# Late sums copied a pair earlier, and a scan whose input is kept in SBUF

**Profiler page.** One profiled execution on the slowest core, in us unless ns is written; L12 is line 12 of the kernel. 1 busy time (PEld: TensorE's weight loads), 2 busy tenths in 40 slices (PEclk: granted clock), 3 DMA queues, 4 the chain that ended last, 5 costly groups with the idle time before them and its releaser, 6 DMA issues. The chain is left out here.

```text
span 1632.0 us, 23937 instructions
## 1 busy us (share of the span) xinstructions
PE 1549.7 (95%) x8773; PEld 1203.6 (74%) x8773; DVE 876.4 (54%) x2004; ACT 444.2 (27%) x1107; POOL 279.2 (17%) x359
## 2 busy tenths in 40 slices
PE   7999999989998789999999999989999999999997
PEld 6844566654545378888888888868788888888886
DVE  2322122288883457755556763574166555766514
ACT  3001222278883105333330000144251111100001
POOL 0000210000006211899500002646000000000000
PEclk9999999989999889999999999999999999999998
DMA  6119235130007954364424432161212222322201
GB/s 194 52 52 260 75 113 167 37 104 2 1 1 236 360 141 154 105 220 150 155 107 156 128 103 84 65 246 61 92 63 76 79 103 74 107 78 96 85 26 53
DMA packets 140118, 182.16 MB, mean 112 GB/s; under 512 B 30826, under 2 KB 99250, under 8 KB 138978
## 3 DMA queue, kind: packets, MB, share of 16 engines
q1 hardware_dynamic: 136194, 170.15, 31.9%
q0 software_dynamic: 3808, 10.49, 1.9%
HBM read 163.49 MB, written 29.69 MB: 118 GB/s over the span
## 5 line engine op out<-in xcount | busy, mean ns | idle before, releaser
L291 PE MATMUL psum<-xT,l_w 128*128 128x260 f32 x384 | 88.5, 392 | 4.9 <-PEq L116 3.4
L1633 PE MATMUL psum<-proj_w,xT 128*128 128x512 f32 x192 | 93.1, 620 | 0.0
L939 PE MATMUL psum<-xT,l_w 128*128 128x260 f32 x384 | 89.2, 396 | 2.6 <-PEq L116 2.6
L291 PEld LDWEIGHTS psum<-xT,l_w 128*128 128x128 f32 x384 | 74.8, 195 | 17.8 <-issue 5.2
L939 PEld LDWEIGHTS psum<-xT,l_w 128*128 128x128 f32 x384 | 76.0, 198 | 15.2 <-issue 2.7
L1941 PE MATMUL psum<-cmp_xt,cmp_w 64*128 64x256 f32 (+2 forms) x640 | 80.0, 374 | 2.7 <-issue 0.3
L955 PE MATMUL psum<-l_up_t,l_w_sums 128*128 128x260 f32 x336 | 78.2, 382 | 0.0
L2327 ACT ACTIVATE att_p<-att_p,att_low 128x512 f32<-128x512 f32 (+3 forms) x128 | 70.9, 557 | 9.5 <-DVE att_low L2264 9.0
L955 PEld LDWEIGHTS psum<-l_up_t,l_w_sums 128*128 128x128 f32 x336 | 63.8, 190 | 9.8
L1941 PEld LDWEIGHTS psum<-cmp_xt,cmp_w 64*128 64x128 f32 x640 | 53.8, 186 | 17.0 <-issue 14.0
L1167 ACT ACTIVATE l_hidden<-l_tmp 128x260 f32<-128x260 f32 x64 | 26.6, 420 | 144.8 <-DVE l_tmp L1292 144.8
(11 more groups left out here) (547 smaller groups left out, 3193.3 us busy)
## 6 DMA issues: line engine op xcount, KB each, us to landing
l_w<-in_mlp_w SPq DMA_DIRECT2D x16, 2048.0 KB, 8.9
l_w<-in_mlp_w SPq DMA_DIRECT2D x32, 1024.0 KB, 5.1
proj_w<-in_nsa_w_in SPq DMA_DIRECT2D x4, 2048.0 KB, 8.8
cmp_raw<-in_cache_kv_cmp SPq DMA_DIRECT2D x32, 256.0 KB, 2.9
xT<-in_cache_kv_cmp SPq DMA_DIRECT2D x32, 256.0 KB, 3.1
sa_more<-in_cache_kv_sel POOLq DMA_DIRECT2D x52, 128.0 KB, 8.0
sa_more<-in_cache_kv_sel SPq DMA_DIRECT2D x44, 128.0 KB, 8.4
l_w<-in_nsa_w_o SPq DMA_DIRECT2D x2, 2048.0 KB, 12.5
```

What stands on the lines that cost most here:

```text
L291: mm = nc.tensor.matmul(ps[:, n % 8, 0:HALF], w[s][:, k, m * P:(m + 1) * P], src[:, kk, cols(h)], start=(kk == 0), stop=(kk == last))
L939: mm = nc.tensor.matmul(ps[:, n % 8, 0:HALF], w[s][:, k, m * P:(m + 1) * P], src[:, kk, cols(h)], start=(kk == 0), stop=(kk == last))
L1633: mm = nc.tensor.matmul(ps[:, step % 6, :], c.xT[:, k, t * P:(t + 1) * P], w[:, i % 2, k, :], start=(k == 0), stop=(k == KD - 1))
```

**Starting point.**

- median of three runs: 1633.73 us (1629.88 to 1640.12)
- the profiled execution's own time, its span: 1633.73 us, 1632.0 us
- busy in the span: TensorE, VectorE, ScalarE, GpSimd: 1549.7, 876.4, 444.2, 279.2 us
- TensorE busy from 760 to 800 us (up pairs): 40.00 us
- TensorE busy from 800 to 830 us (up pairs): 28.00 us
- GpSimd busy from 760 to 800 us: 36.99 us
- TensorE busy from 1100 to 1150 us (state-space stage): 43.81 us
- granted TensorE clock, 1212 to 1218 us, after 2.38 us of idle TensorE: 0.88
- granted TensorE clock, 820 to 830 us, with 2.00 us of idle TensorE: 1.00

**Computes.**

```python
def sq_relu_mlp(x, w1, w2):
    h = jax.nn.relu(x @ w1)
    return (h * h) @ w2

# s5_mix, cut
a_bar = jnp.exp(a * dt)
bu = jnp.einsum('gnc,btgc->btgn', b_bar, u.astype(jnp.complex64))
bu = bu.at[:, 0].add(a_bar[None] * h_init)
_, h = lax.associative_scan(combine, (a_seq, bu), axis=1)
y = jnp.real(jnp.einsum('gcn,btgn->btgc', c, h)) + d_skip * u
```

**Change tried.** In the MLP, the copies of `up_t` are made by ScalarE during pair 9 instead of at the end of pair 10, and serve pairs 10 and later. The tables k = 6 and k = 7 are turned after pairs 7 and 8 instead of 8 and 9. The waits for the stored tables move with them. In the state-space stage, the phase products are written to `t1`, in SBUF, instead of back into PSUM; the scan reads `t1`; TensorE waits for `x_read` (the states have been read) where it waited for `scanned`; its work is ordered anew; and GpSimd copies the last states chunk by chunk instead of all at the end.

```diff
-    MOVED = PAIRS - 3
+    MOVED = PAIRS - 4
-    TABLE_AT = {0: 0, 1: 1, 2: 2, 4: 3, 5: 4, 6: 5, 8: 6, 9: 7}
+    TABLE_AT = {0: 0, 1: 1, 2: 2, 4: 3, 5: 4, 6: 5, 7: 6, 8: 7}
...
-                    for _ in range((1, 2, 2, 1, 2, 0)[j - 4]):
+                    for _ in range((1, 2, 2, 2, 1, 0)[j - 4]):
                         tables.sp_store(sp, stored)
...
-                    if q != MOVED - 1:
-                        hide(i, (lo, lo + 2, lo + 2, lo)[e], e // 2)
-                    elif e == 3:
+                    if q == MOVED and e == 0:
+                        act.wait_ge(t_moved, 5)
+                    hide(i, (lo, lo + 2, lo + 2, lo)[e], e // 2)
+                    if q == MOVED - 1 and e == 0:
                         tables.all_stored(act)
...
-                        act.wait_ge(t_moved, 5)
-                        act.wait_ge(up_done, 7 * q + 6)
-                        for e in range(4):
-                            hide(8 + 4 * q + e, (lo, lo + 2, lo + 2, lo)[e], e // 2)
...
+                if q + 1 == PAIRS - 3:
+                    tables.all_stored(dve)
                 weight_sum(q + 1, 0)
...
                 if q == PAIRS - 3:
-                    tables.all_stored(dve)
                     hidden_sums(0, 0)
...
+        self.t1 = c.causal[:, 0:2 * QK * NCH].rearrange("p (i x) -> p i x", i=2)
-        S = (6, 4, 2, 6, 4, 2, 6, 6)
+        S = (6, 4, 2, 6, 4, 2, 2, 6)
...
             if k in (3, 5, 4, 6):
-                pe.wait_ge(self.scanned, k - 2)
+                pe.wait_ge(self.x_read, k - 2)
...
             for i in range(2):
+                nc.vector.tensor_mul(four(t1[:, i]), x[:, i, :, 0:NCH], rot[:, 0, qs]).then_inc(self.x_mixed, 1)
                 nc.vector.tensor_mul(four(t2[:, i]), x[:, 1 - i, :, 0:NCH], rot[:, 1, qs]).then_inc(self.x_mixed, 1)
-            dve.wait_ge(self.x_mixed, 6 * k + 2)
-            for i in range(2):
-                nc.vector.tensor_mul(x[:, i, :, 0:NCH], x[:, i, :, 0:NCH], rot[:, 0, qs]).then_inc(self.x_mixed, 1)
...
-            nc.vector.tensor_add(four(packed[:, 0]), x[:, 0], four(t2[:, 0])).then_inc(self.x_mixed, 1)
-            nc.vector.tensor_sub(four(packed[:, 1]), x[:, 1], four(t2[:, 1])).then_inc(self.x_mixed, 1)
+            nc.vector.tensor_add(t1[:, 0], t1[:, 0], t2[:, 0]).then_inc(self.x_mixed, 1)
+            nc.vector.tensor_sub(t1[:, 1], t1[:, 1], t2[:, 1]).then_inc(self.x_mixed, 1)
...
-            pool.sem_inc(self.turned_back, 1)
-        for i in range(2):
-            ve.tensor_copy(self.fin[:, i].rearrange("p (k q) -> p k q", q=QK), self.hxs[:, :, i, :, YCOLS]).then_inc(self.fin_kept, 1)
+            ve.tensor_copy(self.fin[:, :, qs], h[:, :, :, YCOLS]).then_inc(self.turned_back, 1)
```

The new order of TensorE's work in the state-space stage, from `turn_u(4)` on:

```diff
         turn_u(4)
         states_in(1)
+        turn_z(3)
         turn_u(5)
-        turn_z(3)
         states_in(2)
         chunk_outputs(0)
         turn_z(4)
         states_in(3)
+        turn_z(5)
         state_outputs(0)
-        turn_z(5)
         states_in(4)
+        turn_z(6)
+        states_in(5)
         chunk_outputs(1)
-        states_in(5)
-        turn_z(6)
+        turn_y(0)
         state_outputs(1)
         turn_z(7)
+        states_in(6)
         chunk_outputs(2)
-        turn_y(0)
-        states_in(6)
         turn_y(1)
+        states_in(7)
         state_outputs(2)
-        chunk_outputs(3)
-        states_in(7)
-        turn_y(2)
-        state_outputs(3)
-        for k in range(4, KD):
+        for k in range(3, KD):
             chunk_outputs(k)
             turn_y(k - 1)
             state_outputs(k)
```

More of the change, by code:

```diff
@@ L3244, in __init__ @@
         self.x_mixed, self.ah_ready, self.rho_rows_ready = (c.sem(f"ss_{x}") for x in ("x_mixed", "ah_ready", "rho_rows_ready"))
-        self.h_late, self.h_ready, self.fin_kept = c.sem("ss_h_late"), c.sem("ss_h_ready"), c.sem("ss_last_kept")
-        self.hxs = c.vt_all[:].rearrange("p k i q x -> p k (i q x)")[:, :, 0:2 * QK * (YCOLS + 1)].rearrange("p k (i q x) -> p k i q x", i=2, q=QK)
+        self.h_late, self.h_ready = c.sem("ss_h_late"), c.sem("ss_h_ready")
         self.ut = at("ut", [P, G, XCOLS], 0)
@@ L3351, in states_in @@
             elif k == 6:
-                pe.wait_ge(self.ut_kept, 8)
-            elif k == 7:
-                pe.wait_ge(self.scanned, 7)
+                pe.wait_ge(self.x_read, 6)
             for q in range(QK):
@@ L3367, in chunk_outputs @@
             elif k == 3:
-                pe.wait_ge(self.scanned, 6)
+                pe.wait_ge(self.x_read, 7)
             else:
@@ L3393, in turn_y @@
             if k == 0:
-                pe.wait_ge(self.scanned, 5)
+                pe.wait_ge(self.x_read, 5)
             else:
@@ L3404, in last_states @@
             pe.wait_ge(self.x_read, KD)
-            pe.wait_ge(self.scanned, KD)
             if n >= 2:
@@ L3408, in last_states @@
             if n == 4:
-                pe.wait_ge(self.fin_kept, 2)
+                pe.wait_ge(self.turned_back, KD)
             for j in range(4 if n < 4 else 2):
@@ L3460, in pe @@
             state_outputs(k)
-            if k in (4, 5):
-                last_states(2 * k - 8)
-                last_states(2 * k - 7)
+            if k in (3, 4):
+                last_states(2 * k - 6)
+                last_states(2 * k - 5)
             elif k == 6:
@@ L3539, in act @@
                 keep_z(k, b)
[L3540 to L3544, removed]
+        for k in range(KD):
             keep_y(k)
-            if k in (4, 5):
-                keep_states(2 * k - 8)
-                keep_states(2 * k - 7)
+            if k in (3, 4):
+                keep_states(2 * k - 6)
+                keep_states(2 * k - 5)
             elif k == 6:
@@ L3558, in dve @@
         c, nc, ps, rot, rs = self.c, self.c.nc, self.c.psum, self.c.rot, self.rs
-        t2, xs = self.t2, self.xs
+        t1, t2, xs = self.t1, self.t2, self.xs
         Z = (2, 4, 2, 6, 4, 2, 6, 6)
-        S = (6, 4, 2, 6, 4, 2, 6, 6)
+        S = (6, 4, 2, 6, 4, 2, 2, 6)
         def four(x):
@@ L3585, in read @@
             for i in range(2):
+                nc.vector.tensor_mul(four(t1[:, i]), x[:, i, :, 0:NCH], rot[:, 0, qs]).then_inc(self.x_mixed, 1)
                 nc.vector.tensor_mul(four(t2[:, i]), x[:, 1 - i, :, 0:NCH], rot[:, 1, qs]).then_inc(self.x_mixed, 1)
-            dve.wait_ge(self.x_mixed, 6 * k + 2)
-            for i in range(2):
-                nc.vector.tensor_mul(x[:, i, :, 0:NCH], x[:, i, :, 0:NCH], rot[:, 0, qs]).then_inc(self.x_mixed, 1)
             nc.vector.tensor_add(xs[:, :, qs], xs[:, :, qs], x[:, :, :, NCH:]).then_inc(self.x_read, 1)
         def scan(k):
-            x = ps[:, S[k]:S[k] + 2, 0:QK * YCOLS].rearrange("p i (q x) -> p i q x", q=QK)[:, :, :, 0:NCH]
             dve.wait_ge(self.x_mixed, 6 * k + 4)
-            dve.wait_ge(self.x_read, k + 1)
-            packed = ps[:, S[k]:S[k] + 2, 0:QK * NCH]
-            nc.vector.tensor_add(four(packed[:, 0]), x[:, 0], four(t2[:, 0])).then_inc(self.x_mixed, 1)
-            nc.vector.tensor_sub(four(packed[:, 1]), x[:, 1], four(t2[:, 1])).then_inc(self.x_mixed, 1)
+            nc.vector.tensor_add(t1[:, 0], t1[:, 0], t2[:, 0]).then_inc(self.x_mixed, 1)
+            nc.vector.tensor_sub(t1[:, 1], t1[:, 1], t2[:, 1]).then_inc(self.x_mixed, 1)
             if k == 0:
@@ L3605, in scan @@
             for i in range(2):
-                ins = nc.vector.tensor_tensor_scan(self.gs[:, k % 2, i, :], self.rt[:, k], packed[:, i], 0.0, ALU.mult, ALU.add)
+                ins = nc.vector.tensor_tensor_scan(self.gs[:, k % 2, i, :], self.rt[:, k], t1[:, i, :], 0.0, ALU.mult, ALU.add)
             ins.then_inc(self.scanned, 1)
```

**Forecast.** TensorE was taken to set the end in both places changed. From 1633.7 us: -2.0 for earlier copies, +5.4 for table waits, +2 for the clock, -2 for the state-space stage, giving 1637 us, range 1630 to 1642.

**Outcome.** Run time went up by 0.61%.

The change made the kernel slower: the median went from 1634.17 to 1644.51 us, a ratio of 1.0061 with a 95% interval of 1.0044 to 1.0079, so about 10 us (7 to 13). The ratio is taken over the fast executions alone, so it isn't exactly that of the two medians. The profiled execution took 1641.99 us, with a span of 1640.3 us against 1632.0 before.

A forecast was written before the change was run, and what follows sets the result against it.

The forecast's parts named there:

- the sign: Whole kernel: slower, 1637 us against 1633.7; chance 0.97 of staying within 1%, 0.02 of slower by over 1%.
- the state-space term: State-space stage: products in SBUF free PSUM banks when read, VectorE's work stays the same, GpSimd gets small copies; -2 us.
- GpSimd run faster while VectorE is idle: MLP: GpSimd might build the tables faster then, so they are ready in time; total about 1629.5 us.
- the 3 us of waits: State-space stage: waits on the scan and its reader, 1.2 and 0.9 us and smaller ones, which earlier bank release can shorten.
- waits of 1.6 and 3.8 us for tables 6 and 7: MLP, ends of pairs 7 and 8: TensorE waits for tables that GpSimd builds without a pause; together +5.4 us.
- -2.0 us for the earlier copies: Layer-0 MLP: activation-sum copies made one pair earlier finish long before their first reader, removing TensorE's 2.00 us idle.
- +2 us for the clock behind the second wait: MLP, after the longer table wait: a lowered granted clock costs an estimated +2 us.
- The strongest way to the other side: MLP: tables are ready in time after all, only the gains remain, about 1629.5 us; no chance of its own given.

**Why the prediction was wrong.**

The prediction was 1637 us, with a range to 1642; the kernel took 1644.5 us. It was right on the sign: the kernel became slower. The step that failed is the state-space term, "VectorE's work stays the same ... so I expect -2 us": the stage became 7.7 us longer, because VectorE and GpSimd held each other up.

- **The main cause: VectorE and GpSimd delay each other.** VectorE's instruction count and shapes did stay the same, but its time didn't. Before, every one of the adds, subtracts and scans had one input in PSUM; after, both inputs lie in SBUF, and GpSimd reads SBUF at the same time. The scan went from 673 to 1023 ns and the subtract from 423 to 862 ns, GpSimd's sums from 0.69 to 0.95 us at worst, and a chunk of VectorE from 4.68 to 5.83 us. Two runs show that it is the overlap: with four of GpSimd's instructions per chunk left out of the changed kernel, the same VectorE instructions took 679 and 418 ns and the stage 57.3 us instead of 65.5; with the scan put back into PSUM beside a full GpSimd they took 673 and 424 ns. Leaving the same GpSimd work out of the kernel before left its stage at 57.8 us. The Trainium skill states this in "SBUF — State Buffer", section "Who interferes with whom": a VectorE instruction with two SBUF inputs contends with a GpSimd instruction that reads SBUF, and with at most one SBUF input, outside the two-port modes, it doesn't. The trace agrees on both sides, with 862 and 423 ns for the same subtract.

- **The kernel before already showed the price.** In its MLP, VectorE's weight sums have both inputs in SBUF. Here are two of them from the timeline of VectorE (start and length in us), of one line and one shape, the first while GpSimd built table 7 and the second after GpSimd had ended it at 799.7 us:

```profile
793.75 1.71 DVE L653 TENSOR_TENSOR l_up_w_sums<-l_up_w_sums,l_w 128x512 f32<-128x512 f32 x1
...
806.85 0.69 DVE L653 TENSOR_TENSOR l_up_w_sums<-l_up_w_sums,l_w 128x512 f32<-128x512 f32 x1
```

The prediction even had GpSimd run faster while VectorE is idle, for the tables, but didn't carry this over to a scan that it moved into SBUF beside a busy GpSimd.

- **How it reached TensorE.** TensorE takes its next banks as VectorE has read them, so a slower chunk on VectorE becomes waiting: on VectorE's reads TensorE waited 6.7 us, where before it had waited 3.1 us on VectorE and ScalarE in the same part. Behind such waits the granted clock fell to the lower of its two levels, 1.2 of 2.4 GHz (0.50 from 1120 to 1126 us, with 1.00 before through the whole stage), which makes up the rest, about 4 us of the 7.7. That part varies between executions: in a profile with the same waits and the last states copied at the end, one of the two falls was missing and the stage took 62.5 us. With the state-space part alone the kernel took 1638.5 us, ratio 1.0038.

- **The gain that was expected wasn't there either.** The prediction took the 3 us of waits as what an earlier release could shorten. Of these only 1.6 us were waits for the scan; 0.9 us were for VectorE's copy of the inputs (`ut`), which isn't a reader of the scan, and the rest for ScalarE. With GpSimd made lighter, so that the mutual delay is gone, TensorE's waits on VectorE were still 3.1 us and the stage was only 0.4 us shorter than before. VectorE is busy without a pause through the chunks, 4.56 us for each in that run, so the waits follow from its pace, and the earlier release with the new order only moved them.

- **The new order isn't neutral.** The prediction gave it no term. With the scan in SBUF and the old order of TensorE's work the stage took 61.8 us, so the mutual delay by itself costs 4.0 us and the new order up to 3.7 us on top, of which 2.4 us are idle time of TensorE (7.6 against 5.2 us) and the rest is clock. It puts TensorE in front of waits on VectorE where the old order had products of other chunks to do: the transposes of chunk 5, for one, now stand ahead of the state outputs of chunk 0, and TensorE waited 1.67 us there. With the scan in PSUM, where VectorE's instructions are short again, and the banks released after the scan, the stage with the new order took 65.9 us, 8.2 us more than before.

- **The tables in the MLP: right mechanism, sizes a little off.** The prediction had waits of 1.6 and 3.8 us for tables 6 and 7; they were 1.65 and 3.19 us; GpSimd took 17.2 us from the end of the one table to that of the next, where it had taken 17.5. It had -2.0 us for the earlier copies, and that idle time did go. It had +2 us for the clock behind the second wait; that was 1.7 us in the profiled execution (0.73 from 799 to 805 us) and nothing in another with the same waits (1.00); of six profiles with these waits and copies, the clock fell in three. With the MLP part alone the kernel took 1635.8 us, ratio 1.0027, and with the tables moved but the copies left in place the MLP's stretch was 6.7 us longer. So this part is the second cause, about 4 of the 10 us (by the ratio's interval, about 1 to 8 us), where the prediction had 5.4.

- **The strongest way to the other side,** tables that are ready in time, didn't occur: GpSimd gained 0.4 us on table 7, far from the 5 us that it would have taken.

What stays open is how the 7.7 us of the stage divide among the mutual delay, the order and the clock in a typical execution: the waits of TensorE repeat from profile to profile, the fall of the clock behind them doesn't, and the timed ratios carry intervals of 3 to 4 us to either side. With the whole MLP part and the scan in SBUF, but the old order, the ratio was 1.0041, between 1.0027 for the MLP part alone and 1.0061 for the whole change; the intervals of all three overlap, so the shares of the delay and of the order rest on the profiles.

**What to carry to other kernels.**

Moving an operand of VectorE from PSUM to SBUF frees a bank, but look at what GpSimd does at that moment: an instruction with both inputs in SBUF that overlaps GpSimd's work may take twice its time, as the subtract did here, and delays GpSimd as well. Before a consumer is moved forward, read from the trace when its producer ends; an engine without a pause, such as GpSimd with its tables here, can't follow, and the saved idle time comes back as a wait elsewhere. And waits on an engine that is busy throughout, as VectorE was here, didn't get shorter when its buffers came free earlier; they follow from how long its own work takes.

**What the runs showed of the hardware that was not expected.**

- A subtract of 128x256 fp32 elements with both inputs in SBUF took 418 ns beside an idle GpSimd and 862 ns beside one at work; a scan of the same size 679 and 1023 ns. In the chunk shown the ends of the two engines' instructions fall in turn, and the loss per VectorE instruction isn't a share of its own length: 0.44 us on the subtract and 0.34 us on the scan, which is the longer of the two. That each waits for the end of the other's instruction is read from these ends; no run tests it by itself.
- The delay goes both ways: GpSimd's copy of 8 elements per partition took 0.19 us when VectorE worked from PSUM and 0.47 us when it fell beside the scan.
- The same wait of 3.19 us in dense work was followed by a granted clock of 0.73 over the next six microseconds in one profile and 1.00 in another; with the same two waits in the MLP, three profiles show the fall and three don't.
